# The half-swap of rotary embedding: from small DMA copies to matmuls with a signed permutation

**Profiler page.** One profiled execution on the slowest core, in us unless ns is written; L12 is line 12 of the kernel. 1 busy time (PEld: TensorE's weight loads), 2 busy tenths in 40 slices (PEclk: granted clock), 3 DMA queues, 4 the chain that ended last, 5 costly groups with the idle time before them and its releaser, 6 DMA issues.

```text
span 1974.7 us, 34033 instructions
## 1 busy us (share of the span) xinstructions
PE 1957.9 (99%) x13105; PEld 1905.8 (97%) x13105; DVE 1344.1 (68%) x2286; ACT 748.1 (38%) x1253; POOL 35.1 (2%) x27
## 2 busy tenths in 40 slices
PE   9999999999999999999999999999999999999997
PEld 8999999999999999999889899999999999999997
DVE  7666666666666677578777678866666666666666
ACT  6623222322223254146565745552232223222334
POOL 0000000000000000010000100000000000000000
PEclk9999999999999999999999999999999999999999
DMA  4111011110111423210101265301110111011332
GB/s 164 34 53 64 25 60 42 64 53 32 42 64 58 177 72 126 65 33 22 34 23 33 100 211 176 127 22 43 64 64 21 62 44 64 33 52 42 149 96 86
DMA packets 33762, 138.12 MB, mean 70 GB/s; under 512 B 4080, under 2 KB 4856, under 8 KB 31000
## 3 DMA queue, kind: packets, MB, share of 16 engines
q1 hardware_dynamic: 33688, 137.09, 20.2%
HBM read 121.35 MB, written 15.06 MB: 69 GB/s over the span
## 4 chain that ended last, share of the span: by engine, by line
PE 98%; DVE 1%; ACT 0%; DMA 0%; issue 0%; SPq 0%; DVEq 0%
PE PS L453 12%; PE PS L452 12%; PE PS L454 12%; PE PS L494 8%; PE PS L493 8%; PE PS L492 8%; PE PS L501 5%; PE PS L502 5%; PE PS L503 5%; PE PS L712 3%; PE PS L713 2%; PE PS L714 2%; PE PS L760 2%; PE PS L475 2%; PE PS L906 2%; PE PS L908 2%
## 5 line engine op out<-in xcount | busy, mean ns | idle before, releaser
L452 PE MATMUL PS<-h,w_hi 128*128 128x344 f32 x1024 | 327.4, 320 | 0.9 <-DVE y L1936 0.9
L453 PE MATMUL PS<-h,w_hi 128*128 128x344 f32 x1024 | 327.3, 320 | 0.0
L454 PE MATMUL PS<-h,w_lo 128*128 128x344 f32 x1024 | 327.1, 319 | 0.0
L1894 DVE TENSOR_TENSOR y<-y,PS 128x344 f32<-128x344 f32 x432 | 219.4, 512 | 138.4 <-PE PS L454 137.7
L1177 ACT ACTIVATE s_hi<-s_raw 128x512 fp32r<-128x512 f32 x144 | 90.7, 630 | 434.8 <-DVE s_raw L1826 339.1
L1652 DVE TENSOR_TENSOR w_lo<-raw,w_hi 128x1024 fp32r<-128x1024 f32 x168 | 204.4, 1220 | 26.3 <-ACT w_hi L1084 26.3
L452 PEld LDWEIGHTS PS<-h,w_hi 128*128 128x128 f32 x1024 | 192.8, 188 | 2.0 <-issue 1.3
L453 PEld LDWEIGHTS PS<-h,w_hi 128*128 128x128 f32 x1024 | 192.4, 188 | 0.2
L454 PEld LDWEIGHTS PS<-h,w_lo 128*128 128x128 f32 x1024 | 192.2, 188 | 0.0
L501 PE MATMUL PS<-x_hi,w_hi 128*128 128x344 f32 x576 | 184.0, 319 | 0.0
L502 PE MATMUL PS<-x_lo,w_hi 128*128 128x344 f32 x576 | 183.7, 319 | 0.0
(11 more groups left out here) (287 smaller groups left out, 4335.4 us busy)
## 6 DMA issues: line engine op xcount, KB each, us to landing
raw<-in_w_gu SPq DMA_DIRECT2D x96, 512.0 KB, 3.8
raw<-in_w_down SPq DMA_DIRECT2D x48, 512.0 KB, 4.0
raw<-in_w_in SPq DMA_DIRECT2D x22, 512.0 KB, 3.6
raw<-in_w_out SPq DMA_DIRECT2D x19, 512.0 KB, 4.3
stream_x<-resid SPq DMA_DIRECT2D x6, 1376.0 KB, 5.7
resid<-stream_x SPq DMA_DIRECT2D x6, 1376.0 KB, 8.9
resid<-in_x SPq DMA_DIRECT2D x5, 1376.0 KB, 9.9
out_y<-resid SPq DMA_DIRECT2D x4, 688.0 KB, 3.0
```

The source lines that it names most:

```text
L452: nc.tensor.matmul(PS[:, bank, :GW], wh, vh, start=(k == 0), stop=False)
L453: nc.tensor.matmul(PS[:, bank, :GW], wh, vl, start=False, stop=False)
L454: mm = nc.tensor.matmul(PS[:, bank, :GW], wl, vh, start=False, stop=(k == last))
L1894: nc.vector.tensor_tensor(y[:, g, m, :], y[:, g, m, :], PS[:, d % 3, :GW], ALU.add).then_inc(S["unit_evac"], 1)
```

**Starting point.**

| | before |
|---|---|
| median of 3 runs | 1976.52 us (1976.3 to 1976.71) |
| profiled execution | 1976.52 us, its span 1974.7 us |
| granted TensorE clock, mean | 0.998 |
| TensorE matmul busy | 1957.9 us (99%), 13105 instructions |
| VectorE busy | 1344.1 us (68%), 2286 instructions |
| ScalarE busy | 748.1 us (38%) |
| GpSimd busy | 35.1 us (2%) |
| DMA, hardware queue | 33688 packets, 137.09 MB, 20.2% of 16 engines |
| chain that ended last | PE 98%, DVE 1% |

**Computes.**

```python
def partial_rope(x, pos):
    half = ROT_DIM // 2                                   # ROT_DIM = 16
    inv = ROPE_THETA ** (-jnp.arange(half, dtype=jnp.float32) / half)
    ang = pos[:, None] * inv[None, :]
    cos = jnp.cos(ang)[:, None, :]
    sin = jnp.sin(ang)[:, None, :]
    x1, x2, rest = xf[..., :half], xf[..., half:ROT_DIM], xf[..., ROT_DIM:]
    out = jnp.concatenate([x1 * cos - x2 * sin, x2 * cos + x1 * sin, rest], axis=-1)

q, k, v, hq, hf, hi, hg = jnp.split(rms_norm(x) @ w_in, offs, axis=-1)
q = partial_rope(q.reshape(B, T, N_Q_HEADS, HEAD_DIM), pos)
k = partial_rope(k.reshape(B, T, N_KV_HEADS, HEAD_DIM), pos)
```

**Patch.** The copies into `turned` and its clearing are left out. A signed permutation `rot` (128x128, float32) is loaded behind the two tables of the rotary embedding, and TensorE multiplies each operand by it, one float32 matmul for each token group, into PSUM banks 3, 4 and 5, behind the first unit of tiles 2 to 6. VectorE multiplies each of the three banks by the sines into `turned`; the other two operations of the embedding stay as they were. The sign moves from the table of sines into `rot`. The loads of weight tiles 4 to 10 now stand one behind the other in the queue.

```diff
+        rot = put("rot", [P, P], F32, zone + 8 * TOK)
         turned = put("turned", [P, TOK], F32, v_at)
...
             sp.dma_start(rope_s[:], ins["rope"][1]).then_inc(S["rope_in"], 16)
+            sp.dma_start(rot[:], ins["rot"]).then_inc(S["rope_in"], 16)
             sp.dma_start(mixc[:], ins["mixc"]).then_inc(S["mixc_in"], 16)
             sp.dma_start(band[:], ins["band"]).then_inc(S["mixc_in"], 16)
-            def turn(r):
-
-                src, evacs = (Q[:, r - 1], NG * (T_Q + r)) if r else (KR, 2 * NG - 1)
-                sp.wait_ge(S["unit_evac"], EVAC_CREDIT + U_IN + evacs)
-                if r:
-                    sp.wait_ge(S["roped"], r)
-                else:
-                    sp.wait_ge(S["mem_zero"], 1)
-                for h0 in (0, HEAD):
-                    for to, of in ((h0, h0 + ROT // 2), (h0 + ROT // 2, h0)):
-                        sp.dma_start(turned[to:to + ROT // 2], src[of:of + ROT // 2, 0:TOK]).then_inc(S["rot_done"], 16)
-
-            load(G_IN + 4, 0, ins["w_in"][4])
-            for r in range(5):
-                turn(r)
-                load(G_IN + 5 + r, (5 + r) % 2, ins["w_in"][5 + r])
-            for n in range(10, EARLY + 2):
+            for n in range(4, EARLY + 2):
                 load(G_IN + n, n % 2, ins["w_in"][n])
...
+            def rotate(r):
+
+                src = Q[:, r - 1] if r else KR
+                if r == 0:
+                    pe.wait_ge(S["rope_in"], 48)
+                    pe.wait_ge(S["root_done"], norm_no[("S", 1, NG - 1)] + 1)
+                for g in range(NG):
+                    evacs = 3 * (T_Q + r - 1) + g + 1 if r else 2 * g + 1
+                    pe.wait_ge(S["unit_evac"], EVAC_CREDIT + U_IN + evacs)
+                    if r:
+                        pe.wait_ge(S["rot_read"], 3 * (r - 1) + g + 1)
+                    nc.tensor.matmul(PS[:, 3 + g, :GW], rot[:], src[:, g * GW:(g + 1) * GW], start=True, stop=True)\
+                        .then_inc(S["rot_done"], 1)
+
...
-            early_tile(2, {1: values_by_token})
-            for n in range(3, EARLY):
+            early_tile(2, {0: lambda: rotate(0), 1: values_by_token})
+            for n in range(3, 7):
+                early_tile(n, {0: lambda: rotate(n - 2)})
+            for n in range(7, EARLY):
                 early_tile(n, {})
...
-                            pe.wait_ge(S["root_done"], norm_no[("S", 1, NG - 1)] + 1)
+                            pe.wait_ge(S["rot_read"], 15)
...
-            nc.gpsimd.memset(turned[:], 0.0)
...
                 if r == 0:
-                    dve.wait_ge(S["rope_in"], 32)
-                dve.wait_ge(S["rot_done"], 64 * (r + 1))
-                nc.vector.tensor_tensor(turned[:], turned[:], rope_s[:], ALU.mult).then_inc(S["rot_read"], 1)
+                    dve.wait_ge(S["rope_in"], 48)
+                else:
+                    dve.wait_ge(S["roped"], r)
+                for g in range(NG):
+                    cols = slice(g * GW, (g + 1) * GW)
+                    dve.wait_ge(S["rot_done"], 3 * r + g + 1)
+                    nc.vector.tensor_tensor(turned[:, cols], PS[:, 3 + g, :GW], rope_s[:, cols], ALU.mult).then_inc(S["rot_read"], 1)
                 seq(nc.vector.tensor_tensor(src[:, 0:TOK], src[:, 0:TOK], rope_c[:], ALU.mult))
-                dve.wait_ge(S["rot_read"], r + 1)
+                dve.wait_ge(S["rot_read"], 3 * r + 3)
                 nc.vector.tensor_tensor(src[:, 0:TOK], src[:, 0:TOK], turned[:], ALU.add).then_inc(S["roped"], 1)
...
+            rot[h0 + half + d, h0 + d] = -1.0
+            rot[h0 + d, h0 + half + d] = 1.0
```

More of the change, by code:

```diff
@@ L2533, in tables @@
     rope = np.zeros((2, P, TOK), np.float32)
+    rot = np.zeros((P, P), np.float32)
     rope[0] = 1.0
@@ L2536, in tables @@
         for d in range(half):
-            for at, sign in ((h0 + d, -1.0), (h0 + half + d, 1.0)):
-                rope[0, at], rope[1, at] = np.cos(ang[d]), sign * np.sin(ang[d])
-    return {"ident": ident, "head_ones": head_ones, "mixc": mixc, "band": band, "rope": rope}
+            rot[h0 + half + d, h0 + d] = -1.0
+            rot[h0 + d, h0 + half + d] = 1.0
+            for at in (h0 + d, h0 + half + d):
+                rope[0, at], rope[1, at] = np.cos(ang[d]), np.sin(ang[d])
+    return {"ident": ident, "head_ones": head_ones, "mixc": mixc, "band": band, "rope": rope, "rot": rot}
 def kernel(**inputs):
```

**Predicted.** The prediction took TensorE to set the pace in projection tiles 2 to 6: five groups at 0.87 us, 4.35 us, plus 0.1 to 0.5 us for waits and the first group, gave 1981.0 us, range 1980.2 to 1982.2 us.

**After the run.** The kernel now needs 0.52% more time.

| | before | after |
|---|---|---|
| median of five runs | 1976.52 us (1976.2 to 1976.71) | 1987.1 us (1985.74 to 1987.4) |
| ratio, with its 95% interval | | 1.0052 [1.0041, 1.0063] |
| profiled execution, its span | 1976.52 us, 1974.7 us | 1986.83 us, 1985.0 us |
| granted TensorE clock, mean of the profiled execution | 0.998 | 0.997 |
| TensorE matmul busy | 1957.9 us, 13105 records | 1968.2 us, 13135 records |

What follows compares the result with a forecast made beforehand.

Steps and rivals of the forecast that it cites:

- the price of a matmul: Projection tiles 2 to 6: full-fp32 matmuls cost 0.87 us for three, 2.31 us for eight; five groups of three add 4.35 us.
- the removed copies: Tiles 2 to 6: twenty copies, one clearing and VectorE's 0.69 us wait go; none held TensorE up, so nothing comes back.
- VectorE had room: Tiles 2 to 6: one 1.23 us multiplication becomes three PSUM reads; the idle 2.24 us per round takes up the difference.
- The 64 KB table: First group: its table, loaded third in a row of loads, may come late; covered within the estimated 0.1 to 0.5 us.
- The group had no wait ahead of it: Added groups, tiles 2 to 6: operands were evacuated most of a unit earlier, so no wait was expected in a group.
- the 0.1 to 0.5 us that the prediction allowed for added semaphore waits: Added groups: estimated 0.1 to 0.5 us for semaphore waits between the matmuls and for the first group's possibly late table.
- The other way out: Later mixing stage: a phase shift closes small TensorE gaps, returning half a microsecond, about 1980.3 us; chance of within 0.2%: 0.21.
- everything behind tile 6 would move by the same amount: Behind tile 6: every engine is displaced by the same amount, so nothing is given back there.

**Why the prediction had the direction right and the size wrong.**

**The main cause: an added full-fp32 matmul takes 0.58 us of TensorE's time, and the fifteen stand on the path in full.** The prediction said 1981.0 us, slower by 4.5; measured were 1987.1 us, slower by 10.6. With the fifteen matmuls left out and everything else of the change kept, the kernel took 1976.73 us beside 1976.76 us before. With nothing but fifteen such matmuls added to the kernel before, it took 1987.52 us in the median, and 1986.38 us in the one run of four whose mean clock shows no spell of the lower clock (below). In the profiled execution after, the groups account for 8.66 us of the delay.

**The step that failed is the price of a matmul.** The prediction took 0.87 us for three matmuls and 2.31 us for eight from the chain of the sums of squares, and summed 5 x 0.87 = 4.35 us. The counts behind those steps are counts of records, and a full-fp32 matmul leaves two. The loop of the kernel says so. `KT` is 8, so a sum of squares that has been folded runs over four tiles, and the chain shows it as "x8"; one that hasn't runs over eight, and shows as "x16":

```python
tiles = KT // 2 if n in fold_no or n in y_fold_no else KT
...
for m in range(tiles):
    mm = nc.tensor.matmul(PS[:, 3 + i % 2, :GW], ones[:], sq_bufs[sq_no[n]][:, m, :], ...)
```

So 2.31 us is the step of four matmuls, 0.58 us each. The "x3" was no group of three either: it was the part of another folded sum that fell inside the stretch that was looked at, 26 to 28 us. With a longer stretch the chain of the kernel before shows the whole sum, and at 758.70 us it has the one that isn't folded:

```profile
27.26 2.31 PE PS L475 x8
...
758.70 4.63 PE PS L475 x16
```

Fifteen matmuls are thirty records and 8.7 us, twice the 4.35 us of the sum. The kernel that issues each added matmul twice confirms the price: thirty of them delay what follows by 17.4 us.

**The kind of the operands sets that price.** Fifteen fp32r matmuls of the same size, added to the kernel before at the same places, made three records a group and took 0.47 us a group, where full fp32 took 1.74 us. The ratio is 3.7. The Trainium skill, page "FP8 and Floating Point Precision", section "TensorE Precision Notes", says that true FP32 makes four passes through the array. This case's trace agrees roughly with the cost that this suggests: an estimate from this page of the Trainium skill and the fp32r step of 0.158 us is 4 x 0.158 = 0.63 us, and the measured step is 0.58 us. The trace shows it as two records of 0.289 us and not as four.

**What the prediction said of the removed copies and of VectorE held.** Nothing came back from the removed copies: TensorE hadn't waited for them, and the change without its matmuls ran as fast as the kernel before. VectorE had room: its three reads of PSUM take 1.60 us where one multiplication took 1.23 us, and its idle time at the end of a round is 3.24 us, against 2.24 us before. The 64 KB table, issued at 771.3 us and landed 4.2 us later, was there before the first group at 776.87 us. The group had no wait ahead of it, and the 0.1 to 0.5 us that the prediction allowed for added semaphore waits weren't used.

**The other way out, half a microsecond coming back in the later mixing stage, didn't happen.** The delay of 8.66 us behind tile 6, the last tile with a group, was still 8.5 to 8.7 us at the end of that stage. That everything behind tile 6 would move by the same amount held up to there, but not to the end: a sum of squares in the output projection lost another 0.2 to 0.3 us.

**The rest of the 10.6 us is mostly a spell of the lower clock that part of the runs have.** The prediction had no term for it. In the output projection the granted clock falls to 0.50, the 1.2 GHz level, for some 3 us behind 16 four-column matmuls (32 records), and the spell costs about 1.5 us. Three of the five timed runs after have the mean clock of 0.997 that goes with it, and they are the ones above 1987 us. The five runs of before that they are compared with were all between 1976.2 and 1976.71 us, below the times that go with a spell, so the median difference holds about 1.4 us that another draw of runs could have left out. The spell needs neither the change nor its matmuls: of 19 further runs of the kernel before, eight lay at 1978.0 to 1978.2 us with the mean clock of 0.997, and the change without its matmuls showed the spell in its trace. Whether the change makes it more frequent isn't shown. The Trainium skill, page "TensorE: Matmul & The Clock Gate", section "What's actually happening", says that the window of activity by which the clock is gated runs freely and doesn't start afresh with a kernel. A spell that comes in one execution and not in the next of the same kernel fits this, but no run here shows the window itself.

**What stays open.** The two timed runs after with a mean clock of 0.998, at 1985.74 and 1985.77 us, are 9.2 us above the 1976.5 us of before. 8.66 us of this are the matmuls, and some 0.5 us remain. In the profiled execution after, 0.2 to 0.3 us beyond the groups and the spell stand at one sum of squares, which began 0.11 us behind the fold by VectorE for which it waits; where only the matmuls were added to the kernel before, the same sum lost 0.6 us behind the same fold. So a delay of TensorE alone can open small waits later on. That they make up the 0.5 us in the unprofiled runs is only argued, and why the fold comes later against TensorE than before isn't shown. Why the spell comes in one execution and not in another stays open too, and so does one execution after of 1988.12 us with a mean clock of 0.998.

**What to carry to other kernels.**

Before a price per matmul is taken from a count in the profile, divide the records by the calls in the source: the full-fp32 matmuls here have two, so a step divided by its records is half of what a call costs. The count has to be looked up for each kind of operation: the eight float32 transposes of 128x128 against the identity, behind the second unit of tile 2, left eight records. And a group at the edge of the chosen stretch is cut, so its count is not that of the loop. Where TensorE sets the pace, moving a cheap, hidden copy onto it is paid in full, here 8.7 us for copies that had cost nothing; a full-fp32 matmul took 3.7 times as long as an fp32r one of the same size. And where some runs have a spell of lower clock and others don't, runs with the same mean clock are compared: 1.5 us of chance is a third of the 4.35 us that was forecast.

**What the runs showed of the hardware.**

A 128x128 by 128x344 matmul in full fp32 steps by 0.58 us in two records of 0.289 us, one in fp32r by 0.158 us in one record, both at a granted clock of 1.00. The granted clock fell to 0.50 while TensorE was busy 2.00 of 2 us in the records, behind a run of four-column matmuls. This stands in four of the six traces kept, and the mean clock parts the runs of one and the same program, the kernel before, into eleven at 1976.5 us and eight at 1978.1 us.
